# Five layer norms of a float32 transformer kernel, worked in two halves of the tokens

## The chip, the cores and the metric

One core of a Trainium2 chip runs the whole program in one launch. The metric is the device time of that core in microseconds; lower is better. TensorE (PE) multiplies, VectorE (DVE), ScalarE (ACT) and GpSimd (POOL) do the elementwise work, SyncE (SP) issues transfers. Each engine runs its own list of instructions in order, and semaphores tie the lists together.

## The reference

Two blocks follow each other on 512 tokens of 1024 features, all in float32. Each has a mixer and a feed-forward net, each of them followed by a layer norm of the residual sum. The first block has one mixer (a windowed mean, "pool") and one net; the second has latent attention and a net, and then a Hyena convolution and a net. With the norm behind the pool mixer there are six norms.

```
def layer_norm_2(x, g, b):
    xf = x.astype(jnp.float32)
    mu = jnp.mean(xf, -1, keepdims=True)
    var = jnp.mean(jnp.square(xf - mu), -1, keepdims=True)
    return ((xf - mu) * lax.rsqrt(var + NORM_EPS) * g.astype(jnp.float32) + b.astype(jnp.float32)).astype(x.dtype)
...
def conv_ffn(x, w_up, w_conv, w_down):
    h = dwconv_centred(x @ w_up, w_conv)
    a, g = jnp.split(h, 2, axis=-1)
    return (jax.nn.silu(g) * a) @ w_down
...
    for i in range(DEPTH_2):
...
            m = mla_mixer(x, cos, sin, ...)
...
            m = hyena_mixer(x, ...)
        x = layer_norm_2(DEEPNORM_ALPHA * x + m, ln1_g[i], ln1_b[i])
        x = layer_norm_2(DEEPNORM_ALPHA * x + conv_ffn(x, w_up[i], w_conv[i], w_down[i]), ln2_g[i], ln2_b[i])
```

## The kernel before

**Layout.** The residual `X` stands transposed: 1024 features are 8 tiles of 128 partitions, and the 512 tokens lie along the free axis. A norm's mean and variance are therefore sums over partitions and over 8 tiles, and TensorE makes them by multiplying with constant columns. The program runs norm 0 (in the start), the net of block one, norm 1, attention, norm 2, a net, norm 3, Hyena, norm 4, a net, norm 5, and the store. Norms 1, 3 and 5 (odd) follow a net's down product, norms 2 and 4 (even) an output product of 8 chunks (`out_linear`).

**Products.** A float32 product is three passes on rounded operands: high by high, low by high, high by low (`mm3`, L518 to L520). So each weight needs a high part (ACT, `w_hi`, L1119) and a low part, raw minus high (GpSimd, `w_lo`, L1610), and so does each activation (`AH` and `AL`). Weights come in 250 chunks of 128x1024. SP fetches a chunk into one of two raw buffers, ACT and then GpSimd split it into one of two pairs of places (`w_slots`; a few chunks have further places, `EXTRA`), and TensorE waits for chunk c with `chunk(c)`. In the text c is the first chunk of the weights behind a norm, c+1 to c+3 the next three.

**A norm.** `gather` on DVE takes each output tile from PSUM into `X`. After five tiles TensorE makes a provisional mean (`leading_mean`, L690), which DVE subtracts from all tiles ("centring", L2007), so that squares can start early. ACT squares the tiles (L1250), DVE adds up the squares (L1990) and, for tiles 5 to 7, the values (L2018, L2023: `x_sum`). When the last tile is added, `norm` on TensorE makes both sums as columns (L677), the remaining shift of the mean (L710) and, after DVE has formed the variance (L1942 to L1944) and GpSimd its power of minus one half (L1626), rows of that power spread over the partitions (L684). Between these steps it multiplies 6, 3 and 8 times into a bank that nobody reads (`keep_busy`, L696). Then DVE subtracts the shift (L1936) and scales (L1953) tile by tile, ACT makes `AH` (L1267) and the new residual (L1272), and DVE makes `AL` (L1958). `three_with_norm` (L545, L549) runs the next three chunks side by side, tile by tile as `AH` and `AL` come.

**Order.** All engines' lists are written out by hand. During a norm GpSimd has the low parts of c+1 (in two pieces of 128x512, L1617, around the power), c+2 and c+3.

Of the kernel before, what the change touches and what calls it, by code (L numbers as in the profile page):

```python
# [513 lines left out]
def tensor_program(PE, B, S):  # L514
# [21 lines left out]
    def three_with_norm(c, i):  # L536

        blocks = []
        for k in range(KD):
            PE.wait_ge(S.ln_hi, 8 * i + k + 1)  # L540
            for m in range(3):
                if k == 0:
                    blocks.append(chunk(c + m))
# [2175 lines left out]
```

## Time and profile before

| what | value |
|---|---|
| time, median of 3 runs | 1805.78 us (1804.6 to 1806.86) |
| the profiled execution's own time | 1806.09 us |
| its span in the profile | 1804.8 us |
| TensorE busy | 1755.3 us, 97% of the span |
| DVE, ACT, POOL busy | 53%, 34%, 39% |
| mean granted TensorE clock | 0.988 |

The span is what the profiler recorded from the first to the last instruction; the execution's own time is 1.29 us longer. A row's start is in microseconds from the span's start. A busy TensorE also counts the multiplications that nobody reads, so 97% says how little it stands still and not how much of it is needed.

### The profile page before, as it was taken

To read this page: it belongs to the slowest core of one execution; us is meant where nothing else is said; L and a number is where in the kernel's file an instruction comes from. 1 tells how busy PE (TensorE), PEld (TensorE's weight loads), DVE (VectorE), ACT (ScalarE), POOL (GpSimd) and SP (SyncE) were. 2 spreads that over 40 slices of the span, in tenths; PEclk is the share of its full clock that TensorE was granted. 3 is DMA by queue.
4 is the path that set the end of the run, shared out by engine and by line. 5 is a ranking of instruction groups with operands and counts; after the bars stand their busy time and mean duration, and the time that the engine had idled before them with its cause. 6 is when DMAs were issued, how large, how long until landed. Compare 5 with 4: busy or idle time off the path is not lost.

```text
span 1804.8 us, 19463 instructions
## 1 busy us (share of the span) xinstructions
PE 1755.3 (97%) x7744; PEld 1399.1 (78%) x7744; DVE 950.4 (53%) x1360; ACT 621.2 (34%) x879; POOL 701.1 (39%) x321
## 2 busy tenths in 40 slices
PE   8999999999999999999999999999999999999996
PEld 4456888888887667788888888788888788888885
DVE  8787433321365875664444213687785754444124
ACT  2524222221244554243333213532233533333222
POOL 2112444444433021334444444365553344444442
PEclk9999999999999999999999999999999999999998
DMA  9873422332221020223223222522223233322321
GB/s 360 299 282 117 138 96 94 98 101 94 94 84 62 10 70 24 82 76 100 94 96 103 94 94 93 187 94 88 87 94 109 78 94 99 100 94 93 104 95 71
DMA packets 54538, 195.76 MB, mean 108 GB/s; under 512 B 6188, under 2 KB 7406, under 8 KB 52590
## 3 DMA queue, kind: packets, MB, share of 16 engines
q1 hardware_dynamic: 52781, 188.37, 31.0%
q10 hardware_dynamic: 1666, 6.14, 1.0%
q8 instruction: 61, 1.00, 0.2%
q14 instruction: 30, 0.25, 0.0%
HBM read 181.90 MB, written 12.58 MB: 108 GB/s over the span
## 4 chain that ended last, share of the span: by engine, by line
PE 84%; DVE 10%; POOL 2%; issue 2%; ACT 1%; DMA 1%; SPq 0%; DVEq 0%; ACTq 0%; POOLq 0%
PE ps L518 25%; PE ps L520 25%; PE ps L519 25%; PE ps L545 2%; PE ps L574 1%; PE ps L549 1%; DVE mod_ring L1775 1%; POOL w_lo L1610 1%; DVE softmax_stats L2144 1%; DVE filter_taps L1839 1%; PE ps L677 1%; DMA mod_ring<-in_mod_t 1%; PE ps L696 1%; PE ps L561 1%; PE ps L684 0%
## 5 line engine op out<-in xcount | busy, mean ns | idle before, releaser
L1610 POOL TENSOR_TENSOR w_lo<-w_raw,w_hi 128x1024 fp32r<-128x1024 f32 (+1 forms) x234 | 570.4, 2439 | 815.3 <-ACT w_hi L1119 740.4
L1119 ACT ACTIVATE w_hi<-w_raw 128x1024 fp32r<-128x1024 f32 (+1 forms) x238 | 251.3, 1056 | 791.7 <-PE ps L520 760.3
L518 PE MATMUL ps<-act_hi,w_hi 128*128 128x512 f32 x1240 | 485.9, 392 | 5.7 <-DVE x_residual L1861 3.0
L520 PE MATMUL ps<-act_hi,w_lo 128*128 128x512 f32 x1240 | 483.2, 390 | 0.0
L519 PE MATMUL ps<-act_lo,w_hi 128*128 128x512 f32 x1240 | 483.0, 390 | 0.0
L518 PEld LDWEIGHTS ps<-act_hi,w_hi 128*128 128x128 f32 x1240 | 233.0, 188 | 55.4 <-DVE x_residual L1861 3.4
L520 PEld LDWEIGHTS ps<-act_hi,w_lo 128*128 128x128 f32 x1240 | 233.0, 188 | 48.8
L519 PEld LDWEIGHTS ps<-act_lo,w_hi 128*128 128x128 f32 x1240 | 233.1, 188 | 48.5 <-issue 0.7
L518 PE MATMUL ps<-f_hidden_hi,w_hi 128*128 128x512 f32 x528 | 208.2, 394 | 0.0
L520 PE MATMUL ps<-f_hidden_hi,w_lo 128*128 128x512 f32 x528 | 207.4, 393 | 0.0
L519 PE MATMUL ps<-f_hidden_lo,w_hi 128*128 128x512 f32 x528 | 205.6, 389 | 0.0
L1982 DVE SCALAR_TENSOR_TENSOR x_residual<-ps,x_residual 128x512 f32<-128x512 f32 x32 | 22.0, 691 | 191.5 <-PE ps L520 191.4
L519 PEld LDWEIGHTS ps<-f_hidden_lo,w_hi 128*128 128x128 f32 x528 | 99.1, 188 | 23.1 <-issue 0.7
L520 PEld LDWEIGHTS ps<-f_hidden_hi,w_lo 128*128 128x128 f32 x528 | 99.2, 188 | 22.0
L518 PEld LDWEIGHTS ps<-f_hidden_hi,w_hi 128*128 128x128 f32 x528 | 99.2, 188 | 21.2 <-issue 0.7
L2028 DVE SCALAR_TENSOR_TENSOR f_gate<-ps,params,f_gate 128x511 f32<-128x511 f32 x44 | 33.0, 750 | 154.2 <-ACT f_gate L1298 154.2
L2058 DVE TENSOR_TENSOR f_hidden_lo<-f_hidden,f_hidden_hi 128x512 fp32r<-128x512 f32 x66 | 90.4, 1370 | 2.3
L2049 DVE TENSOR_TENSOR f_hidden<-f_gate,ps 128x512 f32<-128x512 f32 x22 | 15.1, 688 | 131.5 <-PE ps L520 129.8
L574 PE MATMUL ps<-filter_taps,dft_table 128*128 128x512 f32 x128 | 60.0, 621 | 4.4 <-ACT even_spectrum L1147 4.4
L2028 DVE SCALAR_TENSOR_TENSOR f_value<-ps,params,f_value 128x511 f32<-128x511 f32 x44 | 33.0, 750 | 58.2 <-ACT f_value L1290 58.0
L574 PEld LDWEIGHTS ps<-filter_taps,dft_table 128*128 128x128 f32 x128 | 25.0, 197 | 36.0 <-issue 28.9
L1303 ACT ACTIVATE f_gate<-f_gate 128x512 f32<-128x512 f32 x44 | 27.8, 632 | 71.8 <-DVE f_gate L2030 71.8
(307 smaller groups left out, 2470.4 us busy)
## 6 DMA issues: line engine op xcount, KB each, us to landing
w_raw<-in_w_stream SPq DMA_DIRECT2D x250, 512.0 KB, 3.4
mod_ring<-in_mod_t SPq DMA_DIRECT2D x18, 512.0 KB, 11.4
x_tokens<-in_mod_t SPq DMA_DIRECT2D x18, 512.0 KB, 9.6
spectra<-filter_spectra SPq DMA_DIRECT2D x16, 512.0 KB, 8.3
hy_filter<-spectra SPq DMA_DIRECT2D x8, 1024.0 KB, 4.8
mod_ring_more<-in_mod_t SPq DMA_DIRECT2D x12, 512.0 KB, 11.5
x_residual<-in_xT ACTq DMA_DIRECT2D x8, 256.0 KB, 11.8
x_tokens<-in_x_tokens SPq DMA_DIRECT2D x1, 2048.0 KB, 13.3
```

The lines of the kernel that those rows point to most:

```text
L518: PE.matmul(o, lh, rh, start=start, stop=False, **kw)
L519: PE.matmul(o, lh, rl, start=False, stop=False, **kw)
L520: return PE.matmul(o, ll, rh, start=False, stop=stop, **kw)
L545: PE.matmul(ps[:, m, :], part[:, k, :], AH[:, k, :], start=(k == 0 and part is blocks[m][0]), stop=False, skip_group_check=True)
L549: ins = PE.matmul(ps[:, m, :], blocks[m][0][:, k, :], AL[:, k, :], start=False, stop=(k == KD - 1), skip_group_check=True)
L574: ins = PE.matmul(ps[:, 4 + f, :], B.tab[:, dft_block(v % 2, parity, k, f), :], B.flt[:, v % 2, q, :], start=(parity == 0 and k == 0), sto ...
L1119: SC.activation(B.weights(c)[0][:, 0:n], B.WR[:, c % 2, 0:n], ACT.Copy).then_inc(S.w_hi, 1)
L1303: SC.activation(B.CG[:, u, :], B.CG[:, u, :], ACT.Silu).then_inc(S.gate, 1)
L1610: GP.tensor_tensor(low[:, 0:n], B.WR[:, c % 2, 0:n], f32(high[:, 0:n]), ALU.subtract).then_inc(S.w_lo, 1)
L1982: return VE.scalar_tensor_tensor(out=X[:, m, :], in0=ps[:, banks[m], :], scalar=1.0 if factor is None else factor[:, m:m + 1], in1=X[:, m, :],
L2028: after(own.mark(VE.scalar_tensor_tensor(out=dst[:, 1:T], in0=ps[:, bank, 0:T - 1], scalar=B.par(name, k), in1=dst[:, 1:T], op0=ALU.mult, ...
L2058: VE.tensor_tensor(B.HL[:, j, :], B.HF[:, u, :], f32(B.HH[:, j, :]), ALU.subtract).then_inc(S.hidden_lo, 1)
```

## The change

Norms 1 to 5 are worked in two halves of 256 tokens, called half 0 and half 1; norm 0 stays. The parts:

- The last output tiles run in halves: tile 7 behind a net (`last_down_tile`, all of half 0 ahead of most of half 1), tiles 6 and 7 in `out_linear` (6 half 0, 7 half 0, 6 half 1, 7 half 1). The sums and rows of half 0 (`half_sums`, `half_rows`) stand inside the last half tile.
- `three_with_norm` runs half 0 of the three chunks, then half 1; the sums of half 1 stand behind its tile k=2 and the rows of half 1 behind k=4. `keep_busy` is gone.
- DVE's lists work on halves. `AL` moves from DVE to GpSimd: 16 subtractions of 128x256 per norm, each waiting for `AH` and the new residual. ACT's new residual is no longer multiplied by alpha; `gather` multiplies instead, inside instructions that were there already.
- The scaled values no longer have an area of their own but six half places in the squares' buffers. The freed area holds two more pairs of weight places, for the last chunk ahead of a norm ("last") and the first behind it ("next").
- The result is stored in 16 half tiles instead of 8 tiles, and a few waits of SP count halves.

```
+    def half_sums(i, h):
+        PE.wait_ge(S.y_sum, 2 * (i - 1) + h + 1)
+        half_columns(1, B.x_sum, h, h == 0)
+        PE.wait_ge(S.sq_added, adds_before(i) + nth_tile(i, 7, h))
+        half_columns(0, B.sq_sum, h, False).then_inc(S.ln_turned, 1)
+        PE.matmul(ps[:, SHIFT_BANKS[h], half(h)], B.mean_w[:, :], B.x_sum[:, half(h)],
+                  start=True, stop=True).then_inc(S.ln_shift, 1)
...
+        sixth = chunk(base + 6)
+        part(sixth, 6, 0, 0, KD).then_inc(S.half_done, 1)
+        seventh = chunk(base + 7)
+        PE.wait_ge(S.x_ready, tiles_before(i) + 5)
+        part(seventh, 7, 0, 0, KD).then_inc(S.half_done, 1)
+        part(sixth, 6, 1, 0, 4)
+        half_sums(i, 0)
+        part(sixth, 6, 1, 4, KD).then_inc(S.w_used, 1)
+        PE.wait_ge(S.x_ready, tiles_before(i) + nth_tile(i, 6, 0) + 1)
+        part(seventh, 7, 1, 0, 3)
+        half_rows(i, 0)
+        part(seventh, 7, 1, 3, KD).then_inc(S.w_used, 1)
...
+        part(0, 14, KF).then_inc(S.half_done, 1)
+        part(1, 6, 10)
+        half_sums(i, 0)
+        part(1, 10, 14).then_inc(S.w_used, 1)
+        part(1, 14, 17)
+        half_rows(i, 0)
+        part(1, 17, KF).then_inc(S.w_used, 1)
...
+            w_lo(FIRST_CHUNK[follows] + 1)
+        GP.wait_ge(S.ln_stat, 2 * i)
+        power(0, slice(0, 2)).then_inc(S.ln_power, 1)
...
+        w_lo(FIRST_CHUNK[follows] + 2)
+        for n in range(2 * KD):
+            h, k = divmod(n, KD)
+            GP.wait_ge(S.ln_keep, halves_before(i) + n + 1)
+            GP.wait_ge(S.ln_hi, halves_before(i) + n + 1)
+            GP.tensor_tensor(B.AL[:, k, half(h)], B.X[:, k, half(h)], f32(B.AH[:, k, half(h)]),
+                             ALU.subtract).then_inc(S.ln_lo, 1)
+            if n == 5:
+                GP.wait_ge(S.ln_stat, 2 * i + 1)
+                power(0, slice(2, 4)).then_inc(S.ln_power, 1)
...
+        for n in range(2 * KD):
+            h, k = divmod(n, KD)
+            SC.wait_ge(S.ln_scaled, halves_before(i) + n + 1)
...
+            SC.activation(X[:, k, half(h)], scaled_place(B, n), ACT.Identity,
+                          bias=bias[:, k:k + 1]).then_inc(S.ln_keep, 1)
+            if n == 2:
+                square(i, 7, 1)
+            elif n == 4 and follows is not None:
+                w_hi(FIRST_CHUNK[follows] + 3)
```

GpSimd at norm 2, before (the last five low parts ahead of the norm, the power, and the chunks behind it):

```order
L1610 TENSOR_TENSOR w_lo<-w_raw,w_hi 128x1024 [waits s_w_hi] x5
L1617 TENSOR_TENSOR w_lo<-w_raw,w_hi 128x512 [waits s_w_hi]
L1626 TENSOR_TENSOR stat<-stat,minus_half 128x4 [waits s_ln_stat]
L1617 TENSOR_TENSOR w_lo<-w_raw,w_hi 128x512 [waits s_w_hi]
L1610 TENSOR_TENSOR w_lo_extra_74<-w_raw,w_hi_extra_73 128x1024 [waits s_w_hi]
L1610 TENSOR_TENSOR w_lo_extra_76<-w_raw,w_hi_extra_75 128x1024 [waits s_w_hi]
```

The same place now:

```order
L1737 TENSOR_TENSOR w_lo_last<-w_raw,w_hi_last 128x1024 [waits s_w_hi]
L1737 TENSOR_TENSOR w_lo_next<-w_raw,w_hi_next 128x1024 [waits s_w_hi]
L1737 TENSOR_TENSOR w_lo<-w_raw,w_hi 128x1024 [waits s_w_hi]
L1754 TENSOR_TENSOR stat<-stat,minus_half 128x2 [waits s_ln_stat]
L1737 TENSOR_TENSOR w_lo_extra_78<-w_raw,w_hi_extra_77 128x1024 [waits s_w_hi]
L1791 TENSOR_TENSOR act_lo<-x_residual,act_hi 128x256 [waits s_ln_hi,s_ln_keep] x6
L1754 TENSOR_TENSOR stat<-stat,minus_half 128x2 [waits s_ln_stat]
L1791 TENSOR_TENSOR act_lo<-x_residual,act_hi 128x256 [waits s_ln_hi,s_ln_keep] x2
L1744 TENSOR_TENSOR w_lo_extra_80<-w_raw,w_hi_extra_79 128x512 [waits s_w_hi]
L1791 TENSOR_TENSOR act_lo<-x_residual,act_hi 128x256 [waits s_ln_hi,s_ln_keep] x3
L1744 TENSOR_TENSOR w_lo_extra_80<-w_raw,w_hi_extra_79 128x512 [waits s_w_hi]
L1791 TENSOR_TENSOR act_lo<-x_residual,act_hi 128x256 [waits s_ln_hi,s_ln_keep] x5
```

The low part of c+1 now stands whole ahead of the first power, that of c+2 behind it, then the 16 low parts of the activations, with the second power behind the sixth of them and the low part of c+3 in two pieces between them.

DVE at norm 2, before, from the last centred tile to the statistics:

```order
L1982 SCALAR_TENSOR_TENSOR x_residual<-ps,x_residual 128x512 [waits s_w_used,s_dve_self]
L1990 TENSOR_TENSOR n_sum_of_squares<-n_squares 128x512 [waits s_ln_square]
L1990 TENSOR_TENSOR n_sum_of_squares<-n_sum_of_squares,n_squares 128x512 [waits s_sq_added,s_ln_square] x4
L1982 SCALAR_TENSOR_TENSOR x_residual<-ps,x_residual 128x512 [waits s_w_used]
L2018 TENSOR_TENSOR x_sum<-x_residual 128x512 [waits s_x_ready]
L1990 TENSOR_TENSOR n_sum_of_squares<-n_sum_of_squares,n_squares 128x512 [waits s_sq_added,s_ln_square]
L1982 SCALAR_TENSOR_TENSOR x_residual<-ps,x_residual 128x512 [waits s_w_used]
L2023 TENSOR_TENSOR x_sum<-x_sum,x_residual 128x512 [waits s_dve_self,s_x_ready]
```

The same place now:

```order
L2184 SCALAR_TENSOR_TENSOR x_residual<-ps,x_residual 128x512 [waits s_w_used,s_dve_self]
L2100 TENSOR_TENSOR n_sum_of_squares<-n_squares 128x512 [waits s_ln_square]
L2100 TENSOR_TENSOR n_sum_of_squares<-n_sum_of_squares,n_squares 128x512 [waits s_sq_added,s_ln_square] x4
L2105 SCALAR_TENSOR_TENSOR x_residual<-ps,x_residual 128x256 [waits s_half_done]
L2112 TENSOR_TENSOR x_sum<-x_residual 128x256 [waits s_x_ready]
L2100 TENSOR_TENSOR n_sum_of_squares<-n_sum_of_squares,n_squares 128x256 [waits s_sq_added,s_ln_square]
L2105 SCALAR_TENSOR_TENSOR x_residual<-ps,x_residual 128x256 [waits s_half_done]
L2119 TENSOR_TENSOR x_sum<-x_sum,x_residual 128x256 [waits s_dve_self,s_x_ready]
```

Ahead of the halves the list is the same; the last five instructions work on 256 tokens and no longer wait for a whole tile 6 or 7.

## Rows read from the trace of the kernel before

**Rows 1.** Page, chain that ended last: shares of the span by engine

```profile
PE 84%; DVE 10%; POOL 2%; issue 2%; ACT 1%; DMA 1%; SPq 0%; DVEq 0%; ACTq 0%; POOLq 0%
```

**Rows 2.** Timeline, TensorE, norm 1: start, duration, engine, line, what, [idle before]

```profile
494.62 0.39 PE L518 MATMUL ps<-f_hidden_hi,w_hi 128*128 128x512 f32 x1
...
509.73 1.55 PE L696 MATMUL ps<-w_hi 128*128 128x512 f32 x6
511.47 1.05 PE L677 MATMUL ps<-mean_weights,x_sum 128*128 128x1 f32 x8 [0.19 <-DVE x_sum L2023]
...
513.82 1.90 PE L696 MATMUL ps<-w_hi 128*128 128x512 f32 x3
...
519.26 0.40 PE L545 MATMUL ps<-act_hi,w_hi 128*128 128x512 f32 x1
...
535.92 0.39 PE L518 MATMUL ps<-act_hi,w_hi_extra 128*128 128x512 f32 x1
```

**Rows 3.** Timeline, TensorE, norm 2: start of tile 6, first matmul behind the three chunks

```profile
741.59 0.40 PE L518 MATMUL ps<-heads_hi,w_hi 128*128 128x512 f32 x1
...
778.99 0.39 PE L518 MATMUL ps<-act_hi,w_hi_extra 128*128 128x512 f32 x1
```

**Rows 4.** Timeline, TensorE, norm 4: the same two, and the power's rows

```profile
1404.76 0.39 PE L518 MATMUL ps<-act_hi,w_hi 128*128 128x512 f32 x1
...
1421.55 1.16 PE L684 MATMUL ps<-identity,stat 128*128 128x128 f32 x8
...
1441.10 0.39 PE L518 MATMUL ps<-act_hi,w_hi_extra 128*128 128x512 f32 x1
```

**Rows 5.** Timeline, TensorE, Hyena: first and 70th of a run of half-width matmuls

```profile
1234.23 0.28 PE L518 MATMUL ps<-dft_inv_hi,hy_product_hi 128*128 128x256 f32 x1
...
1242.50 0.28 PE L518 MATMUL ps<-dft_inv_hi,hy_product_hi 128*128 128x256 f32 x1
```

**Rows 6.** Page, costliest groups: weight loads (count, busy, mean ns, idle before)

```profile
L518 PEld LDWEIGHTS ps<-act_hi,w_hi 128*128 128x128 f32 x1240 | 233.0, 188 | 55.4 <-DVE x_residual L1861 3.4
```

**Rows 7.** Timeline, DVE, norm 2

```profile
739.00 4.87 DVE L2007 TENSOR_TENSOR x_residual<-x_residual,ps 128x512 f32<-128x512 f32 x8 [2.25 <-PE ps L690]
...
746.01 3.08 DVE L1990 TENSOR_TENSOR n_sum_of_squares<-n_sum_of_squares,n_squares 128x512 f32<-128x512 f32 x4
...
749.72 2.18 DVE L2018 TENSOR_TENSOR x_sum<-x_residual 128x512 f32<-128x512 f32 x1
...
753.72 0.69 DVE L2023 TENSOR_TENSOR x_sum<-x_sum,x_residual 128x512 f32<-128x512 f32 x1
```

**Rows 8.** Timeline, GpSimd, norm 2

```profile
748.53 2.81 POOL L1610 TENSOR_TENSOR w_lo<-w_raw,w_hi 128x1024 fp32r<-128x1024 f32 x1 [3.19 <-ACT w_hi L1119]
```

**Rows 9.** DVE, one line (source view): half-width instruction, min/median/max ns

```profile
L1763 DVE SCALAR_TENSOR_TENSOR filter_taps<-sin_turns,filter_taps x9: 424/426/427, 5.8 to 17.8; 128x256 f32<-128x256 f32 x9
```

**Rows 10.** Timeline, GpSimd, Hyena

```profile
1190.33 1.75 POOL L1695 TENSOR_TENSOR x_residual<-x_residual,hy_filter 128x512 f32<-128x512 f32 x1
```

**Rows 11.** Timeline, DVE, the same stretch

```profile
1189.96 0.97 DVE L2252 TENSOR_TENSOR x_residual<-x_residual 128x512 f32<-128x512 f32 x1
1190.85 1.78 DVE L2253 TENSOR_TENSOR x_residual<-x_residual 128x512 f32<-128x512 f32 x1
```

**Rows 12.** Groups by line and shape, GpSimd (count, busy us, mean ns, idle before)

```profile
L1610 POOL TENSOR_TENSOR w_lo_extra<-w_raw,w_hi_extra 128x1024 fp32r<-128x1024 f32 x10 | 24.1, 2412 | 50.5 <-ACT w_hi_extra L1119 50.5
L1617 POOL TENSOR_TENSOR w_lo<-w_raw,w_hi 128x512 fp32r<-128x512 f32 x8 | 10.2, 1272 | 17.6 <-ACT w_hi L1119 17.6
```

**Rows 13.** Timeline, DVE, norm 5: first and last scaled tiles

```profile
1793.55 0.75 DVE L1953 SCALAR_TENSOR_TENSOR n_values<-x_residual,params,ps 128x512 f32<-128x512 f32 x1 [0.96 <-PE ps L684]
...
1799.83 2.06 DVE L1953 SCALAR_TENSOR_TENSOR n_values<-x_residual,params,ps 128x512 f32<-128x512 f32 x3
```

**Rows 14.** Windows: us, engines' busy (instructions), granted TensorE clock, DMA share, GB/s

```profile
515.50:517.40 1.90, 1.90 (x10) 1.89 (x9) 0.86 (x2) 0.00 (x0) 1.90 (x2) 0.50 0.09 11
...
1415.60:1424.50 8.90, 8.13 (x45) 6.11 (x45) 6.95 (x14) 3.40 (x5) 5.29 (x4) 1.00 0.18 59
```

More of the change, by code:

```diff
@@ L261, in __init__ @@
         self.sq_sum = sb("n_sum_of_squares", [P, T])
+        kept_at = sb.at
         self.val = sb("n_values", [P, KD, T])
         stage_at = sb.at
+        sb = Place(nc, kept_at)
+        kept_slots = [tuple(sb(f"w_{part}_{which}", [P, CHUNK], F32R)[:, :] for part in ("hi", "lo"))
+                      for which in ("last", "next")]
+        assert sb.at == stage_at
         sb = Place(nc, stage_at)
@@ L1965, in norm @@
             if k < KD:
-                if i:
-                    after(marks[k])
-                scaled(k, gain, B.val[:, k, :]).then_inc(S.ln_scaled, 1)
-            if k and to_a is not None and not (i == 0 and k == 4):
+                scaled(k, to_a[0], B.val[:, k, :]).then_inc(S.ln_scaled, 1)
+            if k and k != 4:
                 low(k - 1)
-            if i and k + early < KD:
-                marks[k + early] = shifted(k + early)
-        if i == 0:
-            for k in range(KD):
-                scaled(k, keep[0], X[:, k, :]).then_inc(S.ln_scaled_x, 1)
@@ L1977, in gather, with add_square @@
-    def gather(i, done, banks, factor=None):
+        for k in range(KD):
+            scaled(k, keep[0], X[:, k, :]).then_inc(S.ln_scaled_x, 1)
+    def add_square(i, k, h=None):
+        n = nth_tile(i, k, h)
+        VE.wait_ge(S.ln_square, tiles_before(i) + n + 1)
+        if n > 1:
+            VE.wait_ge(S.sq_added, adds_before(i) + n - 1)
+        cols = slice(0, T) if h is None else half(h)
+        VE.tensor_tensor(B.sq_sum[:, cols], B.sq[:, 0, cols] if k == 1 else B.sq_sum[:, cols], B.sq[:, k % 4, cols],
+                         ALU.add).then_inc(S.sq_added, 1)
@@ new lines, in add_half, with sixth_half @@
+    def add_half(i, k, h, done):
+        VE.wait_ge(*done)
+        VE.scalar_tensor_tensor(out=X[:, k, half(h)], in0=ps[:, SPLIT_BANKS[k, h], half(h)],
+                                scalar=B.mod(5)[:, k:k + 1] if i == 1 else 1.0, in1=X[:, k, half(h)],
+                                op0=ALU.mult, op1=ALU.add).then_inc(S.x_ready, 1)
+        VE.wait_ge(S.x_ready, tiles_before(i) + nth_tile(i, k, h) + 1)
+    def sixth_half(i, h, done):
+        add_half(i, 6, h, done)
+        ins = VE.tensor_tensor(B.x_sum[:, half(h)], X[:, 5, half(h)], X[:, 6, half(h)], ALU.add)
+        add_square(i, 6, h)
+        return own.mark(ins)
@@ L1980, in add, with gather @@
+    def gather(i, done, halves, banks, factor=None):
         def add(m):
             VE.wait_ge(*done(m))
+            if i >= 2 and m < LEAD:
+                return VE.scalar_tensor_tensor(out=X[:, m, :], in0=X[:, m, :], scalar=ALPHA_2, in1=ps[:, banks[m], :],
+                                               op0=ALU.mult, op1=ALU.add).then_inc(S.x_ready, 1)
             return VE.scalar_tensor_tensor(out=X[:, m, :], in0=ps[:, banks[m], :],
```

405 lines of the change are left out of this document (248 added, 157 removed).

## The prediction

> **What bounds the kernel now.** I first read the chain that ended last: TensorE holds 84% of it, DVE 10% [rows 1]. So the kernel is a row of matmuls, and what a norm costs is what stands between the last useful matmul ahead of it and the first useful one behind it. The timeline of TensorE at norm 1 shows that. Tile 7 starts at 494.62 and its 66 matmuls end at 509.73, where the useless multiplications begin; the sums start at 511.47, and the first of the three chunks only at 519.26, 9.5 us later [rows 2]. The three chunks last 16.7 us, to 535.92. From the start of tile 7 to the end of the three chunks norm 1 takes 41.30 us. The even norms, from the start of tile 6, take 37.40 [rows 3] and 36.34 us [rows 4]. These stretches are what the change rebuilds, so I price them whole.
>
> **Useful work in the new stretch.** A half-width matmul with new weights each time: the 70th starts 8.27 us after the first, 0.120 us each [rows 5]. Halving thus costs little: two of them are 0.240, where tile 7 took 15.11/66 = 0.229 for a whole one [rows 2]. The Trainium skill ("TensorE: Matmul & The Clock Gate", Part 3, The mechanism) says that a weight load overlaps running matmuls only where the row groups differ; with full-height weights that would make each of the new loads visible. The trace disagrees: the loads last 0.188 us [rows 6], and the run of half-width ones has a new one every 0.120.
>
> Statistics on TensorE: both columns and the shift take 513.82 - 511.47 = 2.35 us [rows 2], the rows of the power 1.16 [rows 4]; 3.51 in all, in halves as much again.
>
> - Odd norm: 132 halves of tile 7 (15.84), 144 of the three chunks (17.28), statistics 3.51: 36.6 us against 41.30. At most 4.7 to gain.
> - Even norm: 96 halves of tiles 6 and 7 (11.52), 17.28, 3.51: 32.3 against 37.40 and 36.34. At most 5.1 and 4.0.
>
> Without any wait the two odd norms ahead of a chunk and the two even ones would gain 18.5 us together. The rest is the question of which waits come instead.
>
> **Waits at the even norms.** DVE's list ahead of the sums is unchanged in front (centring, tile 5, five square sums); only the halves behind it come sooner. Centring ends at 743.87 [rows 7], and nothing in the change moves it: it waits for `leading_mean`, whose place is the same. Then come add(5) and five square sums, 0.6 to 0.77 each (the four in rows 7: 3.08/4), so about 747.9. TensorE, in the new order, needs 60 halves (6 half 0, 7 half 0, half of 6 half 1) from 741.59, which is 7.2 us: it stands at `half_sums(0)` at 748.8. DVE still has add, `x_sum`, a square sum, add, `x_sum`: five half instructions of 0.425 [rows 9], 2.1 us, so 750.0 if nothing holds them.
>
> Something does. In the trace `x_sum` (L2018), which reads two SBUF operands, started at 749.72 and took 2.18 us instead of 0.69, while GpSimd ran a low part from 748.53 to 751.34 [rows 7, 8]. Such a DVE instruction waits for the GpSimd one. And where a second GpSimd instruction is queued, DVE gets one in between: at 1190.85 a DVE instruction takes 1.78 us, ending 0.55 behind a GpSimd instruction that started at 1190.33, ahead of it, while the DVE one before it got through [rows 10, 11]. In the new order two low parts (c, whose place "next" is free early, then c+1) lie right there, 2.41 us each [rows 12]: ACT makes the high part of c behind the sixth square, about 747.5, so GpSimd has c from 747.85 to 750.25 and holds `x_sum`; then c+1, whose high part ACT made meanwhile, from 750.6 to 753.0, and holds the square sum of 6 half 0. Add and `x_sum` of 7 half 0 follow, to about 754.15. Before, the sum was ready at 754.41 [rows 7]. So the halves bring it 0.3 us earlier, while TensorE comes to it 5.4 us too early, with nothing else in its list. Bounds of that wait: 1.2 (nothing held) and 7.8 (a third low part ahead of it).
>
> The smaller waits of an even norm: the first scaled half waits until DVE is through `x_sum` of 6 half 1, held by the low part of c+2: 0.75 (0 to 2.4). The first `AL` comes behind the same low part on GpSimd: 0.5 (0 to 1.2). The rows of half 1 wait for the second power, which stands behind the sixth `AL`, which needs ACT's sixth residual, behind the high part of c+3: 1.65 (0 to 2.4). An `AL` of 128x256 is about 0.70 by the line through 2.41 and 1.27 [rows 12], under the 1.08 that TensorE needs for a tile of three chunks, so the rest of the low parts keep up; DVE's half instructions, two of 0.425 a tile, too.
>
> Waits 8.3, so 40.6 us: norm 2 loses 3.2, norm 4 4.3 (taking norm 4's DVE for like norm 2's).
>
> **Waits at the odd norms.** Here tile 7 alone lasts 15.8 us, and centring, tile 5, tile 6 and the square sums are done while it runs. `half_sums(0)` is reached after 96 halves, 11.5 us into the tile; half 0 was finished 1.4 us earlier, and add and `x_sum` need 0.85. One low part (that of c+1) lies there; I take half of one, 1.2 (0 to 2.4). The `AL` wait is 0.35, the second power 1.25, for the same reasons as above. Together 2.8: 39.4 us against 41.30, a gain of 1.9; two norms, 3.7.
>
> **The end.** Norm 5 has no chunk behind it. Before, scaling starts at 1793.55, after all sums, and 16 whole instructions on DVE end at 1801.89 [rows 13]. With halves, half 0 is scaled while tile 7 ends, and behind the rows of half 1, at about the same time as before, stand 13 half instructions: 13 x 0.425 = 5.5 instead of 8.3. Gain 2.8 (0 if the second statistics come later by that much, 4 if sooner). The store issues 16 transfers instead of 8, from an earlier start, and ends as before behind the last.
>
> **The clock.** With the 17 dummies of a norm gone, the stalls are bare. In norm 1 the granted clock stood at 0.50 (1.2 GHz) from 515.50 to 517.40, behind a stretch with only small matmuls, and came back during dummies; in norm 4 it stayed at 1.00 [rows 14]. Before, the low clock fell on dummies; now it would fall on real matmuls. A stretch of 1.9 us at half pace costs 0.95. I take 1.0 for each even norm, whose stall is the longest, nothing for the odd: +2.0 (0 to 7).
>
> **Sum.** -3.7 (norms 1 and 3) + 7.5 (2 and 4) - 2.8 (end) + 2.0 (clock) = +3.0. Parts at nothing: moving alpha into `gather` changes operands only; six scaled places are reused after six steps, covered by ACT, which trails by one or two; four prepared columns less in the start lie beside filter work. The profiled execution took 1806.09, so 1809.1; the median lies 0.31 lower: 1808.8.
>
> **Rivals.**
> - A, the sum as it stands, gains of the odd norms and of the end eaten by the even norms: 0.46, 1804.5 to 1813.
> - B, slower by the clock: each of the four norms' bare waits drops TensorE to 1.2 GHz, for some 3.6 us of real work instead of 1.9. 1.8 x 4 = 7.2 in place of 2.0: 1814; with a third low part in the even waits (+2.4 each) 1819. It decides where a wait of about 1.5 us is enough to drop the clock. For it: norm 1 dropped behind small matmuls alone. Against it: norm 4 did not, with 0.77 of its 8.90 us idle [rows 14]. 0.24.
> - C, faster: DVE gets through between the low parts. If c+1's low part starts after the square sum of 6 half 0, the even waits shrink by 2.7 each, the clock with them: 1808.8 - 5.4 - 2.0 = 1801.4; if the odd waits go too, -5.6: 1795.8. For it: ACT must make c+1's high part first, which may come later than I have it. The Trainium skill ("SBUF — State Buffer", Who interferes with whom) has the port pair go to whichever starts first, and says nothing of turns; by that a DVE instruction ready at the end of a low part may well be first. 0.29.
> - D, every new weight load shows: 582 more loads (half of 3 x 132 + 2 x 96 + 4 x 144) of 0.188 us, +109, 1918. Rows 5 speak against it; 0.01.
>
> A change of 0.2%, 3.6 us, is about what a measurement of this kernel tells from none, so "same" is 1802.2 to 1809.4. A gives it 0.3, the upper part of A and B and D slower, C mostly faster: faster 0.27, same 0.33, slower 0.40. The range leaves 1 in 10 on each side: 1796.5 to 1816.
>
> **What would show it.** Right: at norm 2 TensorE idle for 4 to 6 us before the half-width columns, released by DVE's `x_sum`, and in that time one DVE `x_sum` and one square sum of over 2 us beside GpSimd low parts; 39 us for norm 1's stretch. Wrong: an even wait under 3 us (then C), a granted clock of 0.50 in the three chunks at odd norms (B), half-width matmuls further apart than 0.12 at full clock (D).

## The result

The changed kernel takes 1810.44 us (median of 9 runs, 1806.41 to 1812.18) against 1805.4 us before (9 runs, 1803.96 to 1807.12): a ratio of 1.0021 with a 95% interval of 1.0012 to 1.0030. Timed again later (e0 below) it stood at 1.0017 (1.0008 to 1.0026). So it is slower by about 0.2%, just about what a measurement of this kernel can tell. The executions differ with the mean granted clock of TensorE: the four with 0.986 to 0.988 took 1806.4 to 1808.9 us, the five with 0.983 to 0.985 1810.4 to 1812.2, and the profiled one is among the latter. The forecast was 1808.8 us, in a range of 1796.5 to 1816.

The profiled execution took 1811.04 us, its span is 1809.7. Little moved overall, but that is a sum of larger parts of both signs. This table cuts the span at the leading mean (L690 before, L794 after) and at the first full-width matmul behind the three chunks of each norm; each entry is the difference of two starts in TensorE's timeline. An even stretch is 3.6 us longer than in the prediction, which began at tile 6, and an odd one 28.3 us longer than there, where it began at tile 7.

| stretch, us | before | after | difference |
|---|---|---|---|
| start, to behind norm 0 | 164.75 | 165.82 | +1.07 |
| norm 1 | 69.64 | 68.59 | -1.05 |
| norm 2 | 41.04 | 45.62 | +4.58 |
| norm 3 | 69.58 | 68.25 | -1.33 |
| norm 4 | 39.95 | 45.30 | +5.35 |
| norm 5 and store | 62.12 | 58.98 | -3.14 |
| attention and Hyena | 453.07 | 452.56 | -0.51 |
| three nets up to the leading mean | 904.59 | 904.59 | 0.00 |

The nets repeat to 0.03 us in every trace below. Other stretches vary from one execution to the next without any edit in them: the start from 164.8 to 166.4 us, Hyena's part from 249.5 to 253.1, and a norm by 1 us or more with the clock, as e4 will show. The odd norms and the end gained 5.5 us, the even norms lost 9.9.

Norm 2 in TensorE's timeline after the change (answers to [rows 3]):

```profile
737.64 1.02 PE L794 MATMUL ps<-x_sum,lead_weights 128*128 128x512 f32 x2
...
752.17 1.01 PE L773 MATMUL ps<-mean_weights,x_sum 128*128 128x1 f32 x4 [3.67 <-DVE x_sum L2119]
754.66 1.01 PE L773 MATMUL ps<-mean_weights,n_sum_of_squares 128*128 128x1 f32 x4 [1.48 <-DVE n_sum_of_squares L2100]
...
756.75 0.41 PE L589 MATMUL ps<-heads_lo,w_hi 128*128 128x256 f32 x1
756.96 0.41 PE L590 MATMUL ps<-heads_hi,w_lo 128*128 128x256 f32 x1
...
761.01 0.93 PE L788 MATMUL ps<-identity,stat 128*128 128x128 f32 x4
...
761.90 0.28 PE L589 MATMUL ps<-heads_lo,w_hi_last 128*128 128x256 f32 x1
...
763.56 0.28 PE L620 MATMUL ps<-act_hi,w_hi_next 128*128 128x256 f32 x1
...
783.25 0.39 PE L588 MATMUL ps<-act_hi,w_hi_extra 128*128 128x512 f32 x1
```

TensorE stands idle for 3.67 us ahead of the first column (in brackets the idle time and who ended it), makes it, and stands again for 1.48 us ahead of the second. The rows of the power, the last thing that scaling needs, start 6.4 us later than the second column; 21 half-width matmuls stand between them in the list. What ran beside it on DVE (answers to [rows 7]):

```profile
745.00 5.09 DVE L2100 TENSOR_TENSOR n_sum_of_squares<-n_sum_of_squares,n_squares 128x512 f32<-128x512 f32 x4
...
750.45 0.42 DVE L2112 TENSOR_TENSOR x_sum<-x_residual 128x256 f32<-128x256 f32 x1
750.90 0.43 DVE L2100 TENSOR_TENSOR n_sum_of_squares<-n_sum_of_squares,n_squares 128x256 f32<-128x256 f32 x1
...
751.69 0.42 DVE L2119 TENSOR_TENSOR x_sum<-x_sum,x_residual 128x256 f32<-128x256 f32 x1
752.15 2.46 DVE L2100 TENSOR_TENSOR n_sum_of_squares<-n_sum_of_squares,n_squares 128x256 f32<-128x256 f32 x1
```

and on GpSimd (answers to [rows 8]):

```profile
747.17 2.36 POOL L1737 TENSOR_TENSOR w_lo_next<-w_raw,w_hi_next 128x1024 fp32r<-128x1024 f32 x1 [6.13 <-ACT w_hi_next L1243]
751.89 2.43 POOL L1737 TENSOR_TENSOR w_lo<-w_raw,w_hi 128x1024 fp32r<-128x1024 f32 x1 [2.36 <-ACT w_hi L1243]
```

Each of the two low parts holds DVE once: that of c within the four square sums (5.09 us together, where they took 3.08 in [rows 7]), that of c+1 at the square sum of tile 7 half 0 (2.46 us for one of 128x256; the one at 750.90 took 0.43). The clock over the same time, by windows (start to end, us, busy of TensorE, its weight loads, DVE, ACT, GpSimd, granted clock, DMA share, GB/s):

```profile
746.00:748.20 2.20, 2.20 (x21) 2.20 (x20) 1.99 (x3) 1.09 (x2) 1.03 (x1) 1.00 0.00 0
748.20:752.10 3.90, 0.30 (x3) 0.11 (x1) 3.81 (x6) 1.65 (x3) 1.54 (x2) 0.92 0.38 128
752.10:754.60 2.50, 1.01 (x4) 0.93 (x4) 2.47 (x2) 1.08 (x2) 2.22 (x1) 0.50 0.03 10
754.60:761.60 7.00, 6.94 (x30) 6.76 (x31) 2.85 (x10) 0.42 (x1) 3.05 (x2) 0.50 0.40 129
761.60:764.00 2.40, 2.40 (x22) 2.40 (x21) 2.02 (x6) 1.50 (x4) 0.51 (x1) 0.98 0.15 61
```

Behind 3.9 us with almost nothing to do the clock is at 1.2 GHz and stays there for 7.0 us of needed work. Half-width matmuls start 0.21 us apart in it (756.75, 756.96), and 0.12 at the full clock behind it (14 steps from 761.90 to 763.56). Half of the 7.0 us, 3.5, is thus the most that the low clock costs here. Before, at norm 1, it fell on dummies [rows 14].

At the end, behind the second statistics, DVE scales eight half tiles (answers to [rows 13]):

```profile
1802.35 0.48 DVE L2147 SCALAR_TENSOR_TENSOR n_squares<-x_residual,params,ps 128x256 f32<-128x256 f32 x1 [0.24 <-PE ps L788]
...
1805.96 1.26 DVE L2147 SCALAR_TENSOR_TENSOR n_squares<-x_residual,params,ps 128x256 f32<-128x256 f32 x3
```

With the five subtractions between them they need 1807.22 - 1802.35 = 4.87 us. Before, the same thirteen instructions at full width needed 8.34 [rows 13].

### The profile page after: what moved, and what is told of

Read it like the earlier page. It is cut to its first block, busy times and chain, and to the rows that moved or that the text cites. A ratio compares the mean times of both kernels' runs of the same rounds, so it can differ in the third digit from the quotient of the medians.

```text
span 1809.7 us, 20877 instructions
## 1 busy us (share of the span) xinstructions
PE 1748.1 (97%) x8268; PEld 1422.1 (79%) x8268; DVE 945.8 (52%) x1440; ACT 635.9 (35%) x958; POOL 749.6 (41%) x390
## 4 chain that ended last, share of the span: by engine, by line
PE 81%; DVE 11%; issue 2%; DMA 2%; POOL 2%; ACT 2%; SPq 0%; DVEq 0%; ACTq 0%; POOLq 0%
PE ps L588 25%; PE ps L590 24%; PE ps L589 24%; PE ps L620 2%; DMA mod_ring<-in_mod_t 2%; PE ps L655 1%; DVE n_sum_of_squares L2100 1%; PE ps L625 1%; DVE softmax_stats L2348 1%; POOL w_lo L1737 1%; DVE mod_ring L1916 1%; DVE n_squares L2147 1%; DVE probs_t_lo L2400 1%; DVE x_residual L2139 1%; DVE probabilities L2354 0%
## 5 line engine op out<-in xcount | busy, mean ns | idle before, releaser
L1737 POOL TENSOR_TENSOR w_lo<-w_raw,w_hi 128x1024 fp32r<-128x1024 f32 (+1 forms) x231 | 561.9, 2433 | 796.2 <-ACT w_hi L1243 722.1
L1243 ACT ACTIVATE w_hi<-w_raw 128x1024 fp32r<-128x1024 f32 (+1 forms) x231 | 243.9, 1056 | 776.0 <-PE ps L590 742.9
L588 PE MATMUL ps<-f_hidden_hi,w_hi 128*128 128x512 f32 (+1 forms) x546 | 207.7, 380 | 0.0
L590 PE MATMUL ps<-f_hidden_hi,w_lo 128*128 128x512 f32 (+1 forms) x546 | 205.6, 377 | 0.0
L589 PE MATMUL ps<-f_hidden_lo,w_hi 128*128 128x512 f32 (+1 forms) x546 | 204.1, 374 | 0.0
L589 PEld LDWEIGHTS ps<-f_hidden_lo,w_hi 128*128 128x128 f32 x546 | 103.6, 190 | 20.6 <-issue 0.7
L590 PEld LDWEIGHTS ps<-f_hidden_hi,w_lo 128*128 128x128 f32 x546 | 103.7, 190 | 19.6
L588 PEld LDWEIGHTS ps<-f_hidden_hi,w_hi 128*128 128x128 f32 x546 | 103.6, 190 | 18.7 <-issue 0.7
L2182 DVE SCALAR_TENSOR_TENSOR x_residual<-x_residual,ps 128x512 f32<-128x512 f32 x20 | 13.7, 688 | 156.5 <-PE ps L590 156.5
L2228 DVE SCALAR_TENSOR_TENSOR f_value<-ps,params,f_value 128x511 f32<-128x511 f32 x44 | 33.0, 750 | 67.3 <-ACT f_value L1418 67.3
L1791 POOL TENSOR_TENSOR act_lo<-x_residual,act_hi 128x256 fp32r<-128x256 f32 x64 | 47.6, 769 | 16.7 <-ACT x_residual L1396 16.5
```

The costliest lines, as they stand in the source:

```text
L588: PE.matmul(o, lh, rh, start=start, stop=False, **kw)
L589: PE.matmul(o, lh, rl, start=False, stop=False, **kw)
L590: return PE.matmul(o, ll, rh, start=False, stop=stop, **kw)
L1243: SC.activation(B.weights(c)[0][:, 0:n], B.WR[:, c % 2, 0:n], ACT.Copy).then_inc(S.w_hi, 1)
L1737: GP.tensor_tensor(low[:, 0:n], B.WR[:, c % 2, 0:n], f32(high[:, 0:n]), ALU.subtract).then_inc(S.w_lo, 1)
L1791: GP.tensor_tensor(B.AL[:, k, half(h)], B.X[:, k, half(h)], f32(B.AH[:, k, half(h)]), ALU.subtract).then_inc(S.ln_lo, 1)
```

## The experiments

The theory to test: the even norms lose (a) because DVE, held by GpSimd's low parts, brings the sums later than TensorE wants them, and (b) because the bare wait drops the clock and the low clock falls on needed work. The rivals: halving itself costs, or DVE is late by the length of its list alone, or the clock would fall anyway. The table has the stretches of one profiled execution of each run, and the median of all its executions. The runs e1 to e4 were timed together, e5 to e8 together, and e9, e10 and e0 together, each time beside the kernel before; between these groups only the ratios compare.

| run, us | norm 1 | norm 2 | norm 3 | norm 4 | end | median | ratio to before, interval |
|---|---|---|---|---|---|---|---|
| before | 69.64 | 41.04 | 69.58 | 39.95 | 62.12 | 1805.4 | 1 |
| changed | 68.59 | 45.62 | 68.25 | 45.30 | 58.98 | 1810.44 | 1.0021 (1.0012 to 1.0030) |
| e0 changed, again | 68.80 | 45.47 | 68.29 | 45.25 | 58.97 | 1810.06 | 1.0017 (1.0008 to 1.0026) |
| e1 dummies, even norms | 67.24 | 43.22 | 67.47 | 43.26 | 58.96 | 1805.80 | 0.9998 (0.9989 to 1.0008) |
| e2 power first | 68.79 | 44.25 | 68.73 | 44.27 | 58.97 | 1808.40 | 1.0004 (0.9995 to 1.0014) |
| e3 sums later | 68.95 | 44.04 | 66.89 | 43.39 | 58.98 | 1806.07 | 0.9998 (0.9989 to 1.0008) |
| e4 dummies, odd norms | 67.42 | 44.28 | 66.89 | 45.23 | 60.16 | 1808.83 | 1.0016 (1.0007 to 1.0025) |
| e5 e3, tile 6 half 1 split | 67.42 | 44.16 | 68.28 | 43.60 | 59.07 | 1806.59 | 1.0007 (0.9998 to 1.0016) |
| e6 e5 with dummies | 67.75 | 42.15 | 66.83 | 42.20 | 60.20 | 1802.69 | 0.9988 (0.9979 to 0.9996) |
| e7 c's high part sooner | 68.31 | 43.82 | 67.28 | 44.93 | 58.97 | 1806.99 | 1.0005 (0.9995 to 1.0014) |
| e8 e6 and e7 | 67.04 | 41.31 | 66.89 | 41.58 | 60.38 | 1803.32 | 0.9985 (0.9976 to 0.9994) |
| e9 e8, none at norm 5 | 67.57 | 41.31 | 66.88 | 41.50 | 58.98 | 1799.28 | 0.9972 (0.9961 to 0.9982) |
| e10 e9, c+1's high part sooner | 67.46 | 44.64 | 66.95 | 43.34 | 59.05 | 1805.48 | 1.0002 (0.9993 to 1.0011) |

### e1: dummies in the waits of the even norms

```
         part(sixth, 6, 1, 0, 4)
-        half_sums(i, 0)
+        keep_busy(base + 6, 14)
+        half_sums(i, 0, (base + 6, 6))
```

(The second argument puts 6 more between the two columns.)

> At the even norms 14 dummy matmuls (512 columns, nobody reads them) stand ahead of the first sums and 6 more between the two columns, where TensorE now waits 3.8 and 1.7 us; nothing else changes. Theory 'clock': the bare wait drops TensorE to 1.2 GHz and the 10.2 us of low clock at norms 2 and 4 fall on real matmuls, costing 3.5 us each. Then the low phase goes or shrinks to 3.4 us or less, and the time falls by about 7 us, to 1803.5. Rival 'waits': only the waits cost, the dummies fill them and change nothing, 1810 to 1812, or make it worse where they last longer than the wait.

Windows of norm 2, one before and one behind the sums:

```profile
748.20:752.10 3.90, 3.30 (x17) 2.52 (x16) 3.78 (x7) 2.12 (x4) 1.54 (x2) 1.00 0.39 134
...
754.60:761.60 7.00, 6.68 (x54) 6.27 (x53) 6.60 (x16) 3.23 (x8) 4.75 (x5) 1.00 0.40 131
```

The clock stays at 2.4 GHz and 54 matmuls fall into the 7.0 us that held 30. The columns come no sooner, as the dummies take the place of the waits: the second starts 17.09 us behind the leading mean, for 17.02 in the changed kernel. From there to the first matmul of the three chunks it is 5.93 us instead of 8.90. Half a microsecond of that is lost again at the first low part `AL`:

```profile
760.57 0.38 PE L625 MATMUL ps<-act_lo,w_hi_next 128*128 128x256 f32 x1 [0.24 <-POOL act_lo L1800]
```

The even stretches fall by 2.4 and 2.0 us, and the time to that of before (1805.8 us, where 1803.5 was expected). So the clock theory holds, with a smaller price than 3.5 us. (In this trace the clock did not fall at norms 1 and 3 either, which the edit leaves alone; see e4.) Over all the runs the clock fell at both even norms of each of the seven traces without dummies there, and at neither in four of the five with them; e10 is the fifth.

### e2: the first power ahead of c+1's low part

```
+        if follows is not None and i % 2:
             w_lo(FIRST_CHUNK[follows] + 1)
         GP.wait_ge(S.ln_stat, 2 * i)
         power(0, slice(0, 2)).then_inc(S.ln_power, 1)
+        if i % 2 == 0:
+            w_lo(FIRST_CHUNK[follows] + 1)
```

> At the even norms GpSimd's low part of c+1 stands behind the first power instead of ahead of it. Theory 'lock': that low part holds DVE's square sum of tile 7 half 0 (2.46 us instead of 0.41); moved away, the squares' column comes 1.7 us earlier and the low clock ends earlier, so 1.7 to 3 us per even norm, 1804 to 1807. Rival 'length of the list': DVE is late by its own list and the square sum was on no path; 1810, or up to 2 us more per norm since c+1 and c+2 are split later.

DVE at norm 2: the square sum of tile 7 half 0, and the sum of tile 6 half 1 behind it:

```profile
751.52 0.42 DVE L2102 TENSOR_TENSOR n_sum_of_squares<-n_sum_of_squares,n_squares 128x256 f32<-128x256 f32 x1
...
757.53 2.22 DVE L2114 TENSOR_TENSOR x_sum<-x_residual 128x256 f32<-128x256 f32 x1
```

and GpSimd beside the second of them (the low part of c+2):

```profile
757.08 2.39 POOL L1737 TENSOR_TENSOR w_lo_extra<-w_raw,w_hi_extra 128x1024 fp32r<-128x1024 f32 x1
```

The held instruction is free (0.42 for 2.46), and the next DVE sum with two SBUF operands is held instead (2.22; in the changed kernel's trace it took 0.42). This is the lock shown by itself: the same instruction on the same data, with another neighbour. The Trainium skill ("SBUF — State Buffer", Who interferes with whom) has the loser wait for the whole instruction of the other; the 2.2 to 2.5 us here, next to low parts of 2.4, agree.

The second column comes 1.6 us sooner, as expected (15.40 us behind the leading mean, for 17.02). The stretches fall by 1.4 and 1.0 us, but how much of that is the edit's is not shown: the low clock also ended sooner than in the changed kernel's trace, and it can do so without the edit. In e4, whose even norms are those of the changed kernel, norm 2 had the same waits (3.75 and 1.48 us), a low clock up to 758.0 only, and 44.28 us, the same as here. Windows of e2, then of e4:

```profile
750.50:757.00 6.50, 5.46 (x23) 5.28 (x24) 2.94 (x10) 2.05 (x3) 2.92 (x2) 0.50 0.16 66
757.00:760.50 3.50, 3.42 (x29) 3.21 (x27) 3.40 (x5) 0.42 (x1) 2.47 (x2) 0.98 0.47 156
```

```profile
751.50:758.00 6.50, 4.95 (x20) 4.69 (x21) 4.04 (x8) 1.08 (x2) 4.48 (x3) 0.50 0.24 82
758.00:761.50 3.50, 3.50 (x31) 3.50 (x30) 2.74 (x8) 1.36 (x4) 0.80 (x1) 0.98 0.44 150
```

### e3: the sums later in TensorE's list

```
-        half_sums(i, 0)
         part(sixth, 6, 1, 4, KD).then_inc(S.w_used, 1)
         PE.wait_ge(S.x_ready, tiles_before(i) + nth_tile(i, 6, 0) + 1)
-        part(seventh, 7, 1, 0, 3)
-        half_rows(i, 0)
-        part(seventh, 7, 1, 3, KD).then_inc(S.w_used, 1)
+        part(seventh, 7, 1, 0, 5)
+        half_sums(i, 0)
+        part(seventh, 7, 1, 5, KD).then_inc(S.w_used, 1)
+        half_rows(i, 0)
```

> At the even norms the sums of half 0 stand 27 half-width matmuls later in TensorE's list (behind tile 6 half 1 and five steps of tile 7 half 1), the rows behind the whole tile. Theory 'place in the list': TensorE waits with work left that could have run, then runs 21 of those matmuls at the low clock between sums and rows, while rows could be made. Then the wait ahead of the sums falls from 3.8 to about 0.5 us, the three chunks start 4 to 5.5 us earlier, 1800 to 1803. Rival 'DVE chain': the sums are ready no sooner, TensorE waits as long behind the tile as it does ahead of it now, and the clock falls as well: 1808 to 1811.

TensorE at norm 2:

```profile
755.65 0.91 PE L773 MATMUL ps<-mean_weights,n_sum_of_squares 128*128 128x1 f32 x4 [1.82 <-DVE n_sum_of_squares L2100]
...
761.88 0.58 PE L620 MATMUL ps<-act_hi,w_hi_next 128*128 128x256 f32 x1 [1.47 <-ACT act_hi L1394]
```

The wait for `x_sum` is gone, those for the square sum and for the first high part are not: 1.6 and 1.9 us less at the two even norms, not 4 to 5.5 (and at norm 4 the clock was low for a shorter time as well). The place in the list counted for less than half of the loss. What is left are waits for DVE and ACT and the low clock, which this run does not part. Both theories were half right.

### e4: dummies at the odd norms

```
         part(1, 6, 10)
+        keep_busy(base + 20, 6)
         half_sums(i, 0)
```

> At the odd norms 6 dummy matmuls stand ahead of the sums of half 0, where TensorE waits 1.4 us. Theory 'clock': the 3.4 us of low clock at norms 1 and 3 then do not come, 1.4 to 1.7 us each: 1807 to 1808. Rival: the low phase comes from the small column matmuls and not from the wait, so it stays, 1810 to 1811.

The first column of norm 1, with a wait of 0.29 us where the changed kernel had 1.25:

```profile
508.64 0.61 PE L773 MATMUL ps<-mean_weights,x_sum 128*128 128x1 f32 x4 [0.29 <-DVE x_sum L2128]
```

Norms 1 and 3 take 67.4 and 66.9 us instead of 68.6 and 68.3. But without these dummies the odd stretches also came out at 67.2 and 67.5 in e1, and at one of the two norms in e3 (66.9), e5 (67.4) and e7 (67.3): there the clock did not fall. So without the dummies the low clock came at nine of fourteen odd norms (seven traces of two), and with them at none of ten (e4, e6, e8, e9, e10). The length of the wait does not tell which: at norm 3 the clock fell behind 1.24 us in the changed kernel, and it did not behind 1.23 in e3 and 2.0 in e1. That the small column matmuls alone bring it every time is out, for they are there in all of them. At norm 5, where nothing waits, the same dummies cost 1.2 us (60.16 for 58.98), which I had not reckoned with; the ratio hardly moved (1.0016, expected 1807 to 1808 us). Norm 2, where this run changes nothing, took 44.28 us instead of 45.62: a difference of 1.3 us in a single trace need not come from an edit.

### e5 and e6: DVE's list, then dummies as well

e5 keeps e3's order and takes tile 6 half 1 apart on DVE:

```
+        if sixth is not None:
+            add_half(i, 6, 1, sixth)
         statistics(0)
...
-        if sixth is not None:
-            partial = sixth_half(i, 1, sixth)
...
+            if n == 1 and sixth is not None:
+                partial = own.mark(VE.tensor_tensor(B.x_sum[:, half(1)], X[:, 5, half(1)], X[:, 6, half(1)], ALU.add))
+                add_square(i, 6, 1)
```

> The even norms' sums stand later in TensorE's list as in the third run, and DVE takes tile 6 half 1 ahead of the statistics and its sum and square sum behind the second scaled half, so that the low part of c+2 no longer holds a DVE sum ahead of the first scaling. Stretch of an even norm from the leading mean to the end of the three chunks (before 41.05 and 39.95, after 45.6 and 45.3, the third run 44.0 and 43.4 us). Theory 'lock': the sum held for 1.4 us (third run) goes, 42 to 43. Rival: the low parts of the activations, behind that of c+2, decide when the three chunks start, and nothing is won, 44 and 43.4.

No gain over e3 (44.2 and 43.6 for 44.0 and 43.4): its rival won, or the low clock, which came at both, hid the gain. e6 adds dummies (8 between the columns and 4 behind the rows at even norms, 6 at odd ones):

> The run before this one with dummy matmuls in the waits that are left: 8 between the columns and 4 behind the rows at the even norms, 6 ahead of the sums at the odd ones. Theory 'clock': no low phase at any of norms 1 to 4; even stretches 41 to 42.5, odd ones 67.0 (after 68.6 and 68.3), the end as after; 1799 to 1802, faster than before by 0.2 to 0.35%. Rival: the dummies only take the place of waits, even stretches as without them, 1803 to 1805.

With the clock kept up both even stretches fall to 42.2, as expected, and the kernel is faster than before by 0.12% (0.04 to 0.21), less than the 0.2 to 0.35 expected. The end is 1.2 us late by six dummies on the path, which I had expected to cost nothing; TensorE there:

```profile
1783.76 1.55 PE L781 MATMUL ps<-w_hi 128*128 128x512 f32 x6
```

### e7 and e8: c's low part sooner

```
             if m + 1 == 7:
-                for t in range(LEAD + 1):
+                for t in range(4):
                     square(i, t)
+                w_hi(base + 8)
+                for t in range(4, LEAD + 1):
+                    square(i, t)
```

> Only ACT's list at the even norms: the high part of c ahead of the last two squares instead of behind them, so that GpSimd has c's low part some 3 to 4 us earlier, beside DVE's centring (a PSUM operand, not held) as far as the chunk has landed. Theory 'lock': of the 2 us by which that low part holds DVE's four square sums (5.1 us instead of 3.1) half to all goes, the sums come 1 to 2 us earlier, 44 to 45 us per even stretch (after 45.6 and 45.3) and a shorter low clock, 1806 to 1809. Rival: DVE is held as long at another place, or ACT's squares come late by the high part: 45.5, 1810.

DVE at norm 2 in e7:

```profile
744.13 1.76 DVE L2104 TENSOR_TENSOR n_sum_of_squares<-n_squares 128x512 f32<-128x512 f32 x1
746.00 3.08 DVE L2104 TENSOR_TENSOR n_sum_of_squares<-n_sum_of_squares,n_squares 128x512 f32<-128x512 f32 x4
...
751.15 2.45 DVE L2104 TENSOR_TENSOR n_sum_of_squares<-n_sum_of_squares,n_squares 128x256 f32<-128x256 f32 x1
```

Half of the hold went: the four square sums are back at 3.08, the first takes 1.76 for 0.68, and c+1 holds the last as before. Norm 2 gains 1.8 us, norm 4 only 0.4, with the clock low in both. At norm 2 it was low for some 7 us, as at norm 2 of e4 (44.28 us), and not for 10; against that one the gain is 0.5. So alone the edit is worth some 0.4 to 0.5 us per even norm. On top of e6:

> The second run of this call with the earlier high part of c of the third. If its gain adds: even stretches 40 to 41.5, 1797 to 1801. If the same lock only moves, as the second run.

The even stretches reach 41.3 and 41.6, 0.8 and 0.6 us less than e6, a little above the expected range at norm 4; the time, 1803.3, missed the 1797 to 1801.

The three runs with the full clock at the even norms part the loss there, 4.6 us at norm 2 and 5.4 at norm 4. The clock is 2.4 and 2.0 of it (e1), the order of TensorE's and DVE's lists 1.1 at each (e6 against e1), and c's early low part 0.8 and 0.6 (e8 against e6). The rest, 0.3 and 1.6, stays in every run.

### e9, e10 and e0

e9 leaves the dummies out at norm 5:

```
+        if i < 5:
             keep_busy(base + 20, 6)
```

> The eighth run without the dummy matmuls at norm 5, where they made the end 60.4 instead of 59.0 us. Theory: there they stood on the path and the store has no chunk behind it; end 59.0, time 1801 to 1802.5. Rival: the end was late for another reason, 60.4 and 1803.

1799.28 us, 0.9972 (0.9961 to 0.9982): the best version, 0.3% faster than before. The end is 59.0 us again. Its median fell by more than those 1.4 us against e8; in e8's profile TensorE also dropped to a clock of 0.60 for some 4 us in Hyena, behind a wait of 1.9 us on DVE, and in e9's, behind one of 1.7, it did not. That part is not from the edit, since Hyena runs ahead of norm 5. Single executions of e8 took as little as 1799.5 us and of e9 as much as 1803.4.

Against the kernel before, e9 gains 2.1 and 2.7 us at the odd norms and 3.1 at the end; the even norms still cost 0.3 and 1.5 us more. So no run made halving pay at an even norm. A kernel that halves only norms 1, 3 and 5 was not run; by these rows it would be some 1.8 us faster than e9, an estimate.

TensorE's waits from the end of the leading mean to behind norm 2 in e9 (us in total, times, longest):

```profile
PE ps L796 <- POOL stat L1769: 0.9, 1, 0.9
PE ps L625 <- POOL act_lo L1806: 0.4, 1, 0.4
PE ps L620 <- ACT act_hi L1405: 0.2, 1, 0.2
```

against the changed kernel's

```profile
PE ps L773 <- DVE x_sum L2119: 3.7, 1, 3.7
PE ps L773 <- DVE n_sum_of_squares L2100: 1.5, 1, 1.5
PE ps L788 <- POOL stat L1754: 0.5, 1, 0.5
```

e10 moves ACT's high part of c+1 as well:

```
+        if follows is not None:
+            w_hi(FIRST_CHUNK[follows] + 1)
         if i % 2 == 0:
             square(i, 6, 0)
-        if follows is not None:
-            w_hi(FIRST_CHUNK[follows] + 1)
         square(i, 7, 0)
```

> The ninth run with ACT's high part of c+1 ahead of the square of tile 6 half 0 at the even norms, so that GpSimd's low part of c+1 runs some 2.5 us earlier. Theory 'lock': it no longer holds the square sum of tile 7 half 0 (2.5 us) but some 1.2 us of the sum of tile 6 half 0: 0.5 to 1.3 us less per even stretch (41.3 and 41.6 in the eighth run), 1799 to 1801. Rival: the same 2 us of holding only move, no change.

Worse than its rival: DVE's four square sums are held again,

```profile
745.26 5.09 DVE L2115 TENSOR_TENSOR n_sum_of_squares<-n_sum_of_squares,n_squares 128x512 f32<-128x512 f32 x4
```

so tile 6 half 0 comes late, TensorE waits for it ahead of tile 7 half 1, where no dummies stand,

```profile
750.74 0.39 PE L588 MATMUL ps<-heads_hi,w_hi_last 128*128 128x256 f32 x1 [1.84 <-DVE x_residual L2120]
```

and the 8 dummies, which no longer fill a wait, stand on the path. At norm 2 the clock fell behind this wait (0.50 from 751.2 to 754.4), at norm 4 it did not. The stretches are 44.6 and 43.3 us, so both theories missed.

e0 is the changed kernel unaltered:

> The changed kernel again, unaltered, to stand on the same chip beside the other two: 1.001 to 1.003 of before; in its trace low phases at norms 1 to 4 of lengths that may differ from the first trace's, and with them the even stretches (45.6 and 45.3), the stages between the norms the same to 0.3 us.

It repeated: the even stretches within 0.15 us of the first trace.

## Why the prediction was right

The total came out near the measured one, and so did its parts by stretch: odd norms -3.7 forecast, -2.4 measured; even norms and their clock +9.5, measured +9.9; the end -2.8, measured -3.1. The start (+1.07) and attention with Hyena (-0.51) were not in the sum; they vary by themselves.

But by term the errors were larger, and they cancelled; to that extent the near hit is luck. With e1 for the even norms at the full clock and e4 for the odd ones:

| term, us | forecast | measured |
|---|---|---|
| even norms, waits and work | +7.5 | +5.5 |
| odd norms, waits and work | -3.7 | -4.9 |
| clock, all norms | +2.0 | +7.0 |
| end | -2.8 | -3.1 |
| sum | +3.0 | +4.4 |

- **Work in halves.** Confirmed. Half-width matmuls with new weights ran 0.12 us apart at the full clock (761.90 to 763.56 above), and D is out.
- **The even waits, 8.3 us.** From tile 6 norm 2 took 45.62 - 3.65 = 41.97 us; less 32.3 of work leaves 9.7, of which the waits view gives 3.7 + 1.5 + 0.5 = 5.7 (`x_sum`, the square sum, the second power); most of the rest is the low clock. The step that failed is "then c+1, whose high part ACT made meanwhile, from 750.6": ACT made it behind the square of tile 6 half 0, so the low part started at 751.89, and `x_sum` was ready at 752.11, 1.7 us sooner behind the leading mean than worked out. So TensorE stood idle for 3.7 us there, below the 4 to 6 named as the sign of being right. Nor did the low part of c hold an `x_sum`, as that sign said: it came while DVE was still at the four square sums and held those. The late start of c+1 is the condition that C named, but the hold was not lost: it fell on the next DVE instruction, the square sum, which the second column needs. The 0.75 and 0.5 us for the first scaled half and the first `AL` did not show, because the rows of the power came later than both: the 21 matmuls between shift and rows, which I had counted as cover, ran at the low clock. The second power cost 0.5, not 1.65.
- **The clock, 1.0 us per even norm.** Too small by a factor of two or more. 7.0 us of needed work ran at 0.50, not 1.9; e1 takes back 2.4 and 2.0 us. With the 1.2 and 1.4 of the odd norms (e4) it makes 7.0, the upper end of the range given for all norms together (0 to 7). I had sized it by norm 1's 1.9 us over dummies [rows 14]; behind the longer idle time here the clock stayed low for longer.
- **The odd norms, -1.9 each with no clock term.** Measured -1.05 and -1.33; from the start of tile 7 norm 1 took 40.3 us, not the 39 named as a sign. The wait ahead of the sums was 1.25 us (1.2 forecast):

```profile
508.15 0.61 PE L773 MATMUL ps<-mean_weights,x_sum 128*128 128x1 f32 x4 [1.25 <-DVE x_sum L2119]
```

  What is missing is the clock that I put at nothing: B's mechanism, in those executions where the clock fell. It fell on the end of tile 7 and not on the three chunks, where B's sign had it:

```profile
510.30:513.70 3.40, 3.40 (x22) 3.40 (x22) 1.07 (x3) 0.92 (x1) 0.28 (x1) 0.68 0.07 25
...
515.90:523.00 7.10, 6.92 (x57) 6.60 (x55) 6.53 (x18) 6.16 (x15) 4.95 (x8) 1.00 0.05 12
```

  The stretches of e4, at the full clock, are -2.2 and -2.7, even better than forecast.
- **The end, -2.8.** Measured -3.1. Before, too, 13 instructions lay between 1793.55 and 1801.89 and not 16: the three subtractions counted with them had run ahead of 1793.55. So the number of instructions did not fall; each took less time. They took 4.9 us in halves and not 5.5, a gain of 3.5. Scaling began 0.7 us later behind the leading mean, and the program ended 2.5 us behind it instead of 2.9.

So the time is A's, and the price of the clock, 7.0 us in the profiled execution, is B's (7.2): A's number held because the waits at the even norms were shorter and the odd norms better than it said.

## What to carry to other kernels

Before halving a step to overlap it, ask whether the engine that feeds the overlap (here DVE) can be early at all: at the odd norms it could; at the even ones TensorE came to its sums some 4 us sooner and the sum it needed was ready 2.3 us sooner (752.11 for 754.41), so it only waited sooner. Dummy matmuls that look like waste can be paying for the clock; when an overlap removes them, look for the wait that is left and count up to half of the work that runs at the low clock behind it (3.5 us here, of which the dummies gave back 2.0 to 2.4). Put dummies where a wait is, and not where the list is ready, where six of them cost 1.2 us. A GpSimd instruction with SBUF operands can hold a DVE instruction with two SBUF operands for about its own length, and moving it moved the loss to the next such DVE instruction in e2 and e10; in e7, moved back to where DVE reads PSUM, it still held one square sum for half as long. Also, compare single traces only where the granted clock is the same: two of the gains here shrank to 0.5 us or less that way.

## What the runs showed of the hardware

- A wait of 3.7 us in a busy TensorE was followed by 7.0 us of work at 0.50 of the clock. At the odd norms waits of 1.2 to 2.0 us were followed by a low phase in nine cases of fourteen, and the length of the wait did not tell which. Dummy matmuls, six at an odd norm and 12 to 20 at an even one, kept it from falling at all ten odd norms that had them and at nine of ten even ones; the tenth had a wait of 1.8 us elsewhere. A wait is not needed for a fall: before the change the clock stood at 0.50 from 756.6 to 759.8 at norm 2, where TensorE waited for nothing, behind the small matmuls of the columns (from 754.47).
- One low part of 128x1024 on GpSimd (2.4 us) lengthened a DVE instruction with two SBUF operands that ran into it, to between 1.4 and 2.6 us in the cases at norms 1 and 2 of these traces (0.42 alone), while a scaling with a PSUM operand kept its 0.48 us beside one (norm 1 after the change):

```profile
514.29 0.48 DVE L2147 SCALAR_TENSOR_TENSOR n_squares<-x_residual,params,ps 128x256 f32<-128x256 f32 x1 [2.92 <-PE ps L788]
513.91 2.41 POOL L1737 TENSOR_TENSOR w_lo<-w_raw,w_hi 128x1024 fp32r<-128x1024 f32 x1 [3.34 <-ACT w_hi L1243]
```
